# First projections and gate products of a gated DeltaNet layer, taken by pieces of x as they arrive

## The chip, the cores and the metric

The program runs on 8 cores of one Trainium2 chip. Each core is one set of engines: TensorE (PE) multiplies, VectorE (DVE) and ScalarE (ACT) work elementwise, GpSimd (POOL) does some of that too, and SyncE (SP) issues transfers. Each engine takes its instructions in the order in which they were written and waits on semaphores that other engines and transfers raise. The time of a run is that of the slowest core, in device microseconds (us).

## The reference

The input x has 1024 tokens of 1024 numbers. Layer 1 is a gated DeltaNet with 8 heads (x W is one projection of 4112 columns), layer 2 a sliding-window attention; each layer ends in a residual and a layer norm. Cut to what bears on this case:

```
q, k, v, z, beta_logit, a_logit = split(x @ w_in)      # q, k, v: 8 heads of 128; the last two: 8 columns each
q, k, v = silu(causal_conv(q, k, v, 4 taps)); q, k = l2norm(q), l2norm(k)
beta = sigmoid(beta_logit); g = -exp(a_log) * softplus(a_logit + dt_bias)
gc = cumsum(g) in each chunk;  decay = exp(gc_i - gc_j)
u, w = solve(I + tril(beta k k^T * decay), [beta v, beta k exp(gc)])
for each chunk:                                        # the scan
    v_new = u - w state;  o = (q exp(gc)) state + (q k^T * decay) v_new
    state = state * exp(gc_last) + (k exp(gc_last - gc))^T v_new
x = layernorm(alpha * x + (rmsnorm(o) * silu(z)) @ w_out)
```

## The kernel before, in words

Every core computes the output of 128 tokens and, for these, the whole scan over the 1024 tokens before their end. x and the weights are in float32 and are multiplied in three products: a number is cut into a rounded part and a rest (`act_hi`, `act_lo` for x, `w_hi`, `w_lo` for weights), and hi hi, lo hi and hi lo are added.

The projection has 24 tiles of 128 columns (k, v and q of each head). k and v are made for two halves b of 512 tokens, q for the last 260 tokens only: 40 groups. A group is 24 products (8 slices of 128 rows of x times three passes), written two at a time by `project(g, q)` (products at L822). The tiles come in the order of `TILE_ORDER`.

The start is written by hand. SP fetches x in 8 pieces (two row slices of 512 tokens, 512 KB; L628), four at a time, since pieces 4 to 7 use the buffers of the first four; ACT rounds a piece (`act_hi`, L1178); DVE takes the rest (`act_lo`, L1410). ACT's queue fetches the gate weights, 32 columns hi and lo cut out of the full matrix, and the first weight tiles (`w_raw`, L520, rounded at L551, rest at L560). `input_gates(b)` (L806) multiplies a half of x with the gate weights, 16 products, and then group 0 follows; after the second half's gate products groups 1 and 2. In them PE turns the gates (L852) and makes the running sums (L861, L862, L866); from these, a mask of decays is laid out on POOL (L751).

From there the order of every engine is made by `plan()`, a list scheduler: queues of steps, each with a cost and with what it waits for, and ranks of the queues where several could start. `START` is when its clock begins, and `FIRST` the number of groups written by hand. Steps that matter here: the key turns and key products (L875, L883), a head's triangular inverse, built in levels on PE (L911, L914, L934, L939 and L941, L945, L949) with DVE and ACT turning and copying between (L1561 to L1590 on DVE); the scan of a head, each chunk of which is a product with the state (L960), DVE's residual (L1598), a solve (L974), ACT's `v_new` (L1315), an update (L988) and DVE's state (L1609), for the last two chunks also a read-out (L983, L985); the query products (L892, L895); conv taps of a group on DVE (L1429) and its silu (L1446), behind the evacuation from PSUM by ACT (L1206); the output gate products (L837); and the output products (L1012). The values of a head are turned by DVE (L1561), go out to memory (`v_turn`) and come back, and are scaled on POOL (L757).

## Time and profile before

| | us |
|---|---|
| median of three runs | 521.1 |
| lowest, highest | 517.78, 521.31 |
| the profiled execution: its own time | 524.55 |
| its span on core 3, the slowest | 522.7 |
| spans of the 8 cores | 503.5 to 522.7 |
| PE, DVE, ACT, POOL busy | 465.9, 384.9, 262.0, 172.0 |

The time is that of a whole execution, the span runs from the first to the last instruction of a core. The busy times overlap. Waits stand in square brackets behind a row: the idle time of that engine just before it and what ended it. The granted clock is a mean over a stretch.

### The profile page before, as it was taken

How to read it: one execution, taken by the hardware profiler on the slowest of the kernel's cores; microseconds unless marked ns; L12 is line 12 of the kernel's file. 1: busy time of each engine (PE TensorE's matmuls, PEld its weight loads, DVE VectorE, ACT ScalarE, POOL GpSimd, SP SyncE). 2: the span in 40 equal slices, each digit the busy share in tenths (PEclk: the TensorE clock that was granted, in tenths of full speed). 3: DMA queues.
4: the chain of work that ended last, by engine and by line, in shares of the span. 5: the costliest groups of instructions: out<-in, count | busy, mean ns of one | idle time of the engine just before them, and what ended most of it. 6: DMA issues, size and time to landing. Idle time of an engine off the chain costs nothing.

```text
span 522.7 us, 11063 instructions; the slowest of 8 cores (503.5 to 522.7 us)
## 1 busy us (share of the span) xinstructions
PE 465.9 (89%) x4161; PEld 383.9 (73%) x4161; DVE 384.9 (74%) x767; ACT 262.0 (50%) x710; POOL 172.0 (33%) x324
## 2 busy tenths in 40 slices
PE   1899999799998897999999999789998896869983
PEld 0577888588887786888888789568777674757962
DVE  1767888678875786668878888886666658996864
ACT  2666755354663462365475475454352343747740
POOL 4001057360710650640550570460300002495710
PEclk9999999999999799699999999959897997998978
DMA  7813356726326307127517316735432844755311
GB/s 210 251 46 124 94 159 147 180 60 151 92 56 161 79 12 200 39 57 179 107 28 214 93 46 153 175 89 151 120 122 51 317 126 170 235 168 158 125 40 40
DMA packets 60837, 65.70 MB, mean 126 GB/s; under 512 B 38704, under 2 KB 45424, under 8 KB 60784
## 3 DMA queue, kind: packets, MB, share of 16 engines
q1 hardware_dynamic: 45904, 30.85, 22.9%
q10 hardware_dynamic: 14880, 34.15, 22.2%
q8 instruction: 33, 0.54, 0.5%
q14 instruction: 20, 0.16, 0.1%
HBM read 56.95 MB, written 6.98 MB: 122 GB/s over the span
## 4 chain that ended last, share of the span: by engine, by line
PE 67%; DVE 17%; DMA 8%; ACT 4%; issue 2%; ACTq 2%; DVEq 0%; POOL 0%; SPq 0%
PE ps L822 30%; PE ps L837 5%; DMA v_turn<-v_tok 4%; DVE w_lo L560 3%; DVE conv L1429 3%; PE ps L974 3%; PE ps L960 3%; PE ps L988 3%; PE ps L883 3%; PE ps L1164 3%; DMA k_dec<-in_xt 2%; PE ps L1012 2%; ACTq L537 2%; PE ps L806 2%; PE ps L1058 2%
## 5 line engine op out<-in xcount | busy, mean ns | idle before, releaser
L822 PE MATMUL ps<-act_hi,w_hi 128*128 128x512 f32 (+1 forms) x320 | 125.0, 391 | 0.0
L822 PE MATMUL ps<-act_lo,w_hi 128*128 128x512 f32 (+1 forms) x320 | 124.5, 389 | 0.0
L822 PE MATMUL ps<-act_hi,w_lo 128*128 128x512 f32 (+1 forms) x320 | 123.9, 387 | 0.0
L1429 DVE SCALAR_TENSOR_TENSOR conv<-xs,convw,conv 128x512 f32<-128x512 f32 (+1 forms) x120 | 91.5, 763 | 6.2 <-ACT xs L1210 4.5
L551 ACT ACTIVATE w_hi<-w_raw 128x512 fp32r<-128x512 f32 x132 | 76.2, 625 | 31.4 <-PE ps L837 11.4
L560 DVE TENSOR_TENSOR w_lo<-w_raw,w_hi 128x512 fp32r<-128x512 f32 x102 | 67.8, 699 | 14.7 <-ACT w_hi L551 14.5
L822 PEld LDWEIGHTS ps<-act_hi,w_hi 128*128 128x128 f32 x320 | 61.8, 193 | 8.6 <-issue 0.3
L822 PEld LDWEIGHTS ps<-act_hi,w_lo 128*128 128x128 f32 x320 | 61.6, 193 | 8.4
L822 PEld LDWEIGHTS ps<-act_lo,w_hi 128*128 128x128 f32 x320 | 61.8, 193 | 7.8
L757 POOL TENSOR_TENSOR v_tok<-v_tok,sc_rk 128x1024 f32<-128x1024 f32 x8 | 16.7, 2086 | 133.3 <-DMA v_tok<-v_turn 133.3
L777 POOL TENSOR_TENSOR rank<-inverse,blocks 128x24 f32<-128x24 f32 (+10 forms) x120 | 40.7, 339 | 50.9 <-DMA blocks<-blocks_in 32.5
L1315 ACT ACTIVATE v_new<-ps,sc_ssk 128x128 f32<-128x128 f32 x64 | 23.4, 366 | 63.9 <-PE ps L974 55.2
L560 POOL TENSOR_TENSOR w_lo<-w_raw,w_hi 128x512 fp32r<-128x512 f32 x30 | 40.9, 1397 | 30.2 <-ACT w_hi L551 30.2
L780 POOL TENSOR_TENSOR inverse<-inverse,rank 128x24 f32<-128x24 f32 (+10 forms) x120 | 40.3, 336 | 9.4
L1217 ACT ACTIVATE th<-conv 128x512 f32<-128x512 f32 (+1 forms) x40 | 23.4, 584 | 23.2 <-DVE conv L1429 15.2
L1206 ACT ACTIVATE conv<-ps,convw 128x512 f32<-128x512 f32 (+1 forms) x40 | 25.6, 640 | 14.8 <-PE ps L822 9.0
L1609 DVE SCALAR_TENSOR_TENSOR state<-state,sc_elast,ps 128x128 f32<-128x128 f32 x48 | 16.6, 345 | 21.7 <-PE ps L988 21.3
L1598 DVE SCALAR_TENSOR_TENSOR resid<-ps,sc_nexp,v_tok 128x128 f32<-128x128 f32 x56 | 19.4, 349 | 16.5 <-PE ps L960 16.1
L988 PE MATMUL ps<-v_new,k_dec 128*128 128x128 f32 x112 | 24.7, 307 | 5.2 <-ACT v_new L1315 5.2
L974 PE MATMUL ps<-resid,xT 128*128 128x128 f32 x112 | 24.6, 306 | 4.2 <-DVE resid L1598 4.2
L988 PEld LDWEIGHTS ps<-v_new,k_dec 128*128 128x128 f32 x112 | 20.5, 208 | 9.5 <-ACT v_new L1315 7.1
L974 PEld LDWEIGHTS ps<-resid,xT 128*128 128x128 f32 x112 | 20.4, 205 | 8.2 <-DVE resid L1598 5.6
(240 smaller groups left out, 942.6 us busy)
## 6 DMA issues: line engine op xcount, KB each, us to landing
w_raw<-in_w_tiles ACTq DMA_DIRECT2D x24, 512.0 KB, 4.3
w_raw<-in_wb SPq DMA_DIRECT2D x16, 512.0 KB, 4.6
blocks<-blocks_in SPq DMA_DIRECT2D x32, 128.0 KB, 3.8
v_turn<-v_tok ACTq DMA_DIRECT2D x8, 512.0 KB, 4.6
v_tok<-v_turn ACTq DMA_DIRECT2D x32, 128.0 KB, 3.9
w_raw<-in_wa ACTq DMA_DIRECT2D x8, 512.0 KB, 3.9
w_raw<-in_a_w_out ACTq DMA_DIRECT2D x8, 512.0 KB, 3.9
w_raw<-in_b_w_out SPq DMA_DIRECT2D x8, 512.0 KB, 3.9
```

What stands on the lines that cost most here:

```text
L551: act.activation(w_hi[ring_slot(n)][:, cut], w_raw[raw_slot(n)][:, cut], ACT.Copy).then_inc(S["s_whi"], 1)
L560: low = eng.tensor_tensor(w_lo[ring_slot(n)][:, cut], w_raw[raw_slot(n)][:, cut], w_hi[ring_slot(n)][:, cut].bitcast(F32), ALU.subtract)
L777: inner.next(pool.tensor_tensor(part, solved[:, :, 0:rows, m:m + 1].broadcast_to([P, 2, rows, w]), near[:, :, m:m + 1, m + 1:16].broadcast ...
L780: last = pool.tensor_tensor(solved[:, :, 0:rows, m + 1:16], solved[:, :, 0:rows, m + 1:16], part, ALU.add)
L822: mm = pe.matmul(ps[:, g % 2, 0:WIDTH[g]], lhs[:, k * P:(k + 1) * P], rhs[:, k, cols], start=(i == 0), stop=(i == GROUP - 1))
L837: mm = pe.matmul(ps[:, t, :], (act_hi, act_lo)[part][1][:, k, tokens], w, start=(k == 0 and i == 0), stop=(k == NK - 1 and i == PASSES - 1))
L974: pe.matmul(scan.y.rearrange("p (a i) -> p a i", a=4), xT[h % 2][:, c, :], rhs, start=True, stop=True).then_inc(S["s_y" + scan.tail], 1)
L988: pe.matmul(scan.su, k_dec[h % KEY_RING][:, c, :], scan.v_new, start=True, stop=True)\
L1206: act.activation(conv[b][:, :], ps[:, g % 2, CONV_K if kind == "q" else 0:WIDTH[g]], ACT.Copy, scale=convw[:, CONV_K - 1, tile:tile + 1])
L1217: act.activation(th[:, 0:conv[b].shape[1]], conv[b][:, :], ACT.Tanh).then_inc(S["s_th"], 1)
L1315: act.activation(scan.v_new, scan.y, ACT.Copy, scale=sc["cj"][:, h, b:b + 1])\
L1429: ins = dve.scalar_tensor_tensor(conv[b][:, :], xs[b][:, first:first + wide], convw[:, k, tile:tile + 1], conv[b][:, :], ALU.mult, ALU.add)
```

## The change

x is laid out so that a piece is contiguous for each row; the gate weights are an input of their own. Each of the 8 pieces of x has its own buffer (four that later hold keys and values, and four more: `k_dec[2]`, `k_dec[3]`, `nT[0]`, `nT[1]`), and SP fetches weight tile 0 before them. After each piece PE takes 4 gate products and 6 projection products of group b (b is the half), and between pieces it multiplies the identity by itself, 20 times before the first piece and 3 times after each but the last of a half. The gate's turns move to group 2 and its sums to group 3, a fourth group is written by hand, ACT and DVE take their start in another order, and the planner gets another tile order, other ranks and other costs for two numbers.

```diff
-    "k0 k1 v0 q0 v1 k2 v2 q1 k3 q2 v3 k4 "
-    "k5 v4 k6 q3 v5 q4 k7 v6 v7 q5 q6 q7").split()]
+    "k0 k1 v0 v1 k2 k3 q0 q1 v2 q2 k4 v3 "
+    "k5 q3 v4 v5 k6 q4 k7 v6 v7 q5 q6 q7").split()]
...
-FIRST = 3
-
-START, LATENCY = 31.0, (0.1, 0.31)
+FIRST = 4
+
+START, LATENCY = 21.5, (0.1, 0.31)
...
-              (("pe", "scan1 scan0 prep turn halo query level mm out"), ("act", "fetch scan1 decays level gate scan0 end values high query tanh prep sq1 sq0 tail"),
-               ("dve", "scan0 scan1 gate turn prep low tail query piece level"), ("pool", "all"), ("sp", "out into"))
+              (("pe", "scan1 query scan0 turn prep out halo level mm"), ("act", "values tanh scan0 end decays scan1 level prep fetch query high gate tail sq0 sq1"),
+               ("dve", "scan0 query level turn prep scan1 piece gate tail low"), ("pool", "all"), ("sp", "out into"))
...
-            add("sp", "into", ("decays", 0, 0), 2.4, ("dve", "piece", 1, CONV_K - 1))
+            add("sp", "into", ("decays", 0, 0), 10.0, ("dve", "piece", 1, CONV_K - 1))
...
-        x_raw = [flat8(k_dec[0]), flat8(k_dec[1]), flat_v[0], flat_v[1]]
+        x_raw = [flat8(k_dec[0]), flat8(k_dec[1]), flat_v[0], flat_v[1], flat8(k_dec[2]), flat8(k_dec[3]), flat8(nT[0]), flat8(nT[1])]
...
         def _(sp):
+            fetch_slice(sp, 0)
             for n in range(NK):
-                b, j = n // 4, n % 4
-                if n >= 4:
-                    sp.wait_ge(S["s_xlo"], n - 3)
-                sp.dma_start(x_raw[n % 4].rearrange("p (k n) -> p k n", k=2),
-                             xt[:, 2 * j:2 * j + 2, HALF * b:HALF * (b + 1)]).then_inc(s_x[n % 4], 16)
+                sp.dma_start(x_raw[n].rearrange("p (k n) -> p k n", k=2),
+                             xt[:, n // 4, 2 * (n % 4):2 * (n % 4) + 2, :]).then_inc(s_x[n], 16)
                 if n == 3:
                     sp.dma_start(convw[:, :, :], conv_in).then_inc(S["s_small"], 16)
-                    sp.dma_start(bias2[:, :, :], gate_bias.partition_broadcast(P)).then_inc(S["s_small"], 16)
-                    sp.dma_start(norm_g[:, :], a_norm_g.partition_broadcast(P)).then_inc(S["s_small"], 16)
+            sp.dma_start(bias2[:, :, :], gate_bias.partition_broadcast(P)).then_inc(S["s_rest"], 16)
+            sp.dma_start(norm_g[:, :], a_norm_g.partition_broadcast(P)).then_inc(S["s_rest"], 16)
...
         def _(pe):
-            def input_gates(b):
-                for k in range(NK):
-                    if k % 2 == 0:
-                        pe.wait_ge(S["s_xlo"], 4 * b + k // 2 + 1)
-                    for j in range(2):
-                        mm = pe.matmul(ps[0:32, 2 + b, :], wg[:, k, :], (act_hi, act_lo)[j][b][:, k, :],
-                                       start=(k == 0 and j == 0), stop=(k == NK - 1 and j == 1))
-                mm.then_inc(S["s_gates"], 1)
+            def input_gates(b, j):
+                pe.wait_ge(S["s_xlo"], 4 * b + j + 1)
+                for k in (2 * j, 2 * j + 1):
+                    for part in range(2):
+                        mm = pe.matmul(ps[0:32, 2 + b, :], wg[:, k, :], (act_hi, act_lo)[part][b][:, k, :],
+                                       start=(k == 0 and part == 0), stop=(k == NK - 1 and part == 1))
+                if j == 3:
+                    mm.then_inc(S["s_gates"], 1)
...
+            def keep_busy_first(times):
+                for _ in range(times):
+                    pe.matmul(ps[:, 4, 0:P], ident[:, :], ident[:, :], start=True, stop=True)
+
+            pe.wait_ge(S["s_const"], 3)
+            keep_busy_first(20)
             pe.wait_ge(S["s_wglo"], 1)
-            input_gates(0)
-            for q in range(0, GROUP, STEP):
-                project(0, q)
-            input_gates(1)
+            for b in range(2):
+                for j in range(4):
+                    input_gates(b, j)
+                    for q in range(3 * STEP * j, 3 * STEP * (j + 1), STEP):
+                        project(b, q)
+                    if j < 3:
+                        keep_busy_first(3)
+            g_all = sc["g"][:, :, :].rearrange("p h c -> p (h c)")
             for q in range(0, GROUP, STEP):
                 if q == 6:
-                    pe.wait_ge(S["s_const"], 3)
                     pe.wait_ge(S["s_gev"], 2)
...
                     mm.then_inc(S["s_gtr"], 1)
-                project(1, q)
-            g_all = sc["g"][:, :, :].rearrange("p h c -> p (h c)")
+                project(2, q)
             for q in range(0, GROUP, STEP):
...
                       .then_inc(S["s_gc"], 1)
-                project(2, q)
+                project(3, q)
...
             own = Link(act, S["s_act"])
-            act.dma_start(wg_raw[:, :, :], wa_rows[:, :, GATE_COL:GATE_COL + 2 * GH]).then_inc(S["s_wg"], 16)
-            fetch_slice(act, 0)
+            act.dma_start(wg_raw[:, :, :], wg_in).then_inc(S["s_wg"], 16)
             act.wait_ge(S["s_wg"], 16)
             act.activation(wg[:, :, 0:2 * GH], wg_raw[:, :, :], ACT.Copy).then_inc(S["s_wghi"], 1)
+            high_slice(act, 0)
             for n in range(NK):
                 b, j = n // 4, n % 4
-                act.wait_ge(s_x[n % 4], 16 * (n // 4 + 1))
-                act.activation(act_hi[b][:, 2 * j:2 * j + 2, :], x_raw[n % 4].rearrange("p (k n) -> p k n", k=2),
+                act.wait_ge(s_x[n], 16)
+                act.activation(act_hi[b][:, 2 * j:2 * j + 2, :], x_raw[n].rearrange("p (k n) -> p k n", k=2),
                                ACT.Copy).then_inc(S["s_xhi"], 1)
-                if n == 1:
+                if n == 2:
                     fetch_slice(act, 1)
-                if n == 3:
-                    high_slice(act, 0)
...
-            gates_out(0)
-            fetch_slice(act, 2)
             evacuate(0, 0)
             evacuate(0, 1)
-            gates_out(1)
+            fetch_slice(act, 2)
             gate_tanh(0)
             high_slice(act, 1)
+            gates_out(0)
+            gates_out(1)
+            fetch_slice(act, 3)
+            evacuate(1, 0)
+            evacuate(1, 1)
             act.wait_ge(S["s_gd"], 1)
...
             act.activation(gt[:, 6], gt[:, 5], ACT.Ln, bias=1.0).then_inc(S["s_ga"], 1)
-            evacuate(1, 0)
-            evacuate(1, 1)
-            fetch_slice(act, 3)
             gate_tanh(1)
...
                .then_inc(S["s_wglo"], 1)
+            low_slice(dve, 0)
             for n in range(NK):
...
                 cut = (slice(None), slice(2 * j, 2 * j + 2), slice(None))
-                dve.tensor_tensor(act_lo[b][cut], x_raw[n % 4].rearrange("p (k n) -> p k n", k=2),
+                dve.tensor_tensor(act_lo[b][cut], x_raw[n].rearrange("p (k n) -> p k n", k=2),
                                   act_hi[b][cut].bitcast(F32), ALU.subtract).then_inc(S["s_xlo"], 1)
                 if n == 3:
-                    low_slice(dve, 0)
-
-            dve.wait_ge(S["s_small"], 48)
-            dve.tensor_scalar(convw[:, :, :], convw[:, :, :], 0.5, None, ALU.mult).then_inc(S["s_cw"], 1)
+                    dve.wait_ge(S["s_small"], 16)
+                    dve.tensor_scalar(convw[:, :, :], convw[:, :, :], 0.5, None, ALU.mult).then_inc(S["s_cw"], 1)
+
+            dve.wait_ge(S["s_rest"], 32)
             own.next(dve.tensor_scalar(norm_g[:, :], norm_g[:, :], 0.5, None, ALU.mult))
...
                 piece(0, k)
+            low_slice(dve, 1)
+            piece(1, 0)
...
             dve.tensor_tensor(gt[:, 3], gt[:, 1], gt[:, 2], ALU.min).then_inc(S["s_gd"], 1)
-            low_slice(dve, 1)
+            piece(1, 1)
             dve.wait_ge(S["s_ga"], 3)
...
             own.next(dve.reciprocal(sc["beta"][:, :, :], gt[:, 7]))
-            for k in range(CONV_K - 1):
-                piece(1, k)
+            piece(1, 2)
             dve.wait_ge(S["s_gc"], 1)
...
-    shared = {"w_tiles": np.ascontiguousarray(tiles), "wa": wa, "a_w_out": w["a_w_out"][0],
+    gate_columns = wa[:, GATE_COL:GATE_COL + 2 * GH].reshape(NK, P, 2 * GH).transpose(1, 0, 2)
+    shared = {"w_tiles": np.ascontiguousarray(tiles), "w_gates": np.ascontiguousarray(gate_columns), "wa": wa, "a_w_out": w["a_w_out"][0],
...
-            "xt": np.ascontiguousarray(seen.T.reshape(NK, P, SEQ).transpose(1, 0, 2)),
+            "xt": np.ascontiguousarray(seen.T.reshape(NK, P, 2, HALF).transpose(1, 2, 0, 3)),
...
-    order = ("xt", "x_tok", "w_tiles", "wa", "a_w_out", "gate_bias", "conv", "norm_g", "wb", "b_w_out", "sinks",
+    order = ("xt", "x_tok", "w_tiles", "w_gates", "wa", "a_w_out", "gate_bias", "conv", "norm_g", "wb", "b_w_out", "sinks",
```

The planner's order moves steps along the engines. On PE at the end of the projections (L822 before, L820 after, 260 columns: groups of q; the other rows are the scan of heads 5 and 6 and head 6's inverse):

```order
L988 MATMUL ps<-v_new,k_dec 128x128
L822 MATMUL ps<-act_hi,w_lo 128x260
L822 MATMUL ps<-act_hi,w_hi 128x260
L822 MATMUL ps<-act_lo,w_hi 128x260
L822 MATMUL ps<-act_hi,w_lo 128x260
L960 MATMUL ps<-state,kT 128x128
L974 MATMUL ps<-resid,xT 128x128
L988 MATMUL ps<-v_new,k_dec 128x128
L934 MATMUL ps<-xr,nT 32x32 x16
L960 MATMUL ps<-state,kT 128x128
L974 MATMUL ps<-resid,xT 128x128
```

```order
L966 MATMUL ps<-state,kT 128x128
L980 MATMUL ps<-resid,xT 128x128 x2
L994 MATMUL ps<-v_new,k_dec 128x128
L989 MATMUL ps<-state,qT 128x128
L991 MATMUL ps<-v_new,aT 128x128
L994 MATMUL ps<-v_new,k_dec 128x128
L966 MATMUL ps<-state,kT 128x128
L898 MATMUL ps<-ident,qT 128x128 x2
L901 MATMUL ps<-qT,kT 128x128 x2
L835 MATMUL ps<-w_hi,act_hi 128x512
```

The first piece is the order of before, where the levels of head 6's inverse (L934 and on) follow the last projection product; the second is that of the change, from the last projection product on, with no level left between it and the first gate product (L835).

On DVE in the same place, head 6's levels against the conv taps of the last groups, before and after (L1429 and L1434 are conv taps, L1583 and L1589 the copies between levels):

```order
L1429 SCALAR_TENSOR_TENSOR conv<-xs,convw,conv 128x512
L1572 COPY xc<-ps 128x8x16
L1575 STREAM_TRANSPOSE xr<-xc 128x8x32
L1576 STREAM_TRANSPOSE xr<-xc 32x8x32
L1609 SCALAR_TENSOR_TENSOR state<-state,sc_elast,ps 128x128
L1446 SCALAR_TENSOR_TENSOR vT<-th,conv 128x512
L1598 SCALAR_TENSOR_TENSOR resid<-ps,sc_nexp,v_tok 128x128
L1429 SCALAR_TENSOR_TENSOR conv<-xs,convw,conv 128x256
```

```order
L1578 COPY xc<-ps 128x8x16
L1581 STREAM_TRANSPOSE xr<-xc 128x8x32
L1582 STREAM_TRANSPOSE xr<-xc 32x8x32
L1604 SCALAR_TENSOR_TENSOR resid<-ps,sc_nexp,v_tok 128x128
L1434 SCALAR_TENSOR_TENSOR conv<-xs,convw,conv 128x512 x3
L1615 SCALAR_TENSOR_TENSOR state<-state,sc_elast,ps 128x128
L560 TENSOR_TENSOR w_lo<-w_raw,w_hi 128x512
L1589 COPY xr<-ps 32x8x32
```

The copies of head 6's level stand ahead of the last v group's taps now and behind them before; the taps of the q groups (128x256) follow.

## Rows read from the trace of the kernel before

**Rows 1.** Stretches of core 3: PE, PEld, DVE, ACT, POOL busy, clock, DMA, GB/s.

```profile
0.00:11.50 11.50, 0.04 (x1) 0.07 (x2) 1.52 (x2) 2.54 (x3) 5.41 (x26) 1.00 0.73 206
11.50:20.40 8.90, 7.44 (x18) 2.85 (x19) 5.39 (x6) 5.43 (x7) 0.00 (x0) 1.00 0.89 279
...
42.00:333.00 291.00, 280.37 (x2960) 237.39 (x2958) 224.56 (x476) 154.97 (x476) 105.01 (x231) 0.96 0.46 113
333.00:352.00 19.00, 13.51 (x146) 10.68 (x147) 16.66 (x35) 8.66 (x25) 14.61 (x32) 0.63 0.43 119
352.00:389.00 37.00, 35.78 (x389) 29.82 (x389) 23.55 (x52) 15.12 (x39) 4.68 (x3) 0.92 0.45 129
389.00:400.30 11.30, 8.55 (x37) 6.75 (x35) 8.28 (x21) 4.52 (x12) 0.00 (x0) 0.70 0.26 83
400.30:432.30 32.00, 28.53 (x145) 23.11 (x144) 18.89 (x48) 12.68 (x28) 1.39 (x2) 1.00 0.59 189
```

**Rows 2.** Timeline of PE at the start: begin, duration, instruction, idle before.

```profile
14.80 0.63 PE L806 MATMUL ps<-act_hi,wg 128*32 128x512 f32 x1 [1.46 <-DVE act_lo L1410]
15.23 0.63 PE L806 MATMUL ps<-act_lo,wg 128*32 128x512 f32 x1
...
25.62 0.40 PE L806 MATMUL ps<-act_hi,wg 128*32 128x512 f32 x1
25.85 0.40 PE L806 MATMUL ps<-act_lo,wg 128*32 128x512 f32 x1
...
41.66 0.60 PE L875 MATMUL ps<-ident,kT 128*128 128x128 f32 x4
```

**Rows 3.** Timeline of ACT at the start.

```profile
8.80 0.31 ACT L1174 ACTIVATE wg<-state 128x128 fp32r<-128x128 f32 x1 [5.54 <-DMA state<-in_wa]
9.01 1.04 ACT L1178 ACTIVATE act_hi<-k_dec 128x1024 fp32r<-128x1024 f32 x1
```

**Rows 4.** DMA issues: out and in, queue, count, size, median us to landing.

```profile
w_raw<-in_w_tiles ACTq DMA_DIRECT2D x24, 512.0 KB, 4.3
...
state<-in_wa ACTq DMA_DIRECT2D x1, 64.0 KB, 8.0
...
cosr<-in_rope_cos SPq DMA_DIRECT2D x1, 64.0 KB, 1.8
```

**Rows 5.** Timeline of DVE, last piece of x.

```profile
24.87 1.23 DVE L1410 TENSOR_TENSOR act_lo<-v_tok,act_hi 128x1024 fp32r<-128x1024 f32 x1 [0.89 <-ACT act_hi L1178]
```

**Rows 6.** Timeline of ACT, evacuation of q7 in the hole.

```profile
349.80 0.47 ACT L1206 ACTIVATE conv<-ps,convw 128x256 f32<-128x256 f32 x1 [0.55 <-DVE qT L1446]
```

**Rows 7.** Timeline of PE, key products and the projection behind them.

```profile
46.67 1.06 PE L883 MATMUL ps<-kT 128*128 128x128 f32 x8
47.48 0.48 PE L822 MATMUL ps<-act_hi,w_hi 128*128 128x512 f32 x1
```

**Rows 8.** Timeline of POOL, first decay mask.

```profile
50.28 1.09 POOL L751 TENSOR_SCALAR_AFFINE_SELECT decay<-decay 128x1024 f32<-128x1024 f32 x1 [43.45 <-DMA decay<-gc_rows]
```

**Rows 9.** Timeline of PE, a level and two updates of a scan.

```profile
298.07 0.69 PE L934 MATMUL ps<-xr,nT 32*32 32x32 f32 x32
...
332.12 0.38 PE L988 MATMUL ps<-v_new,k_dec 128*128 128x128 f32 x2
...
334.83 0.49 PE L988 MATMUL ps<-v_new,k_dec 128*128 128x128 f32 x2 [0.46 <-ACT v_new L1315]
```

**Rows 10.** Timelines of DVE, POOL and PE: values of heads 0 and 6 to inverses.

```profile
158.74 1.24 DVE L1561 STREAM_TRANSPOSE v_tok<-vT 128x1024 f32<-128x1024 f32 x1
...
212.67 1.05 PE L911 MATMUL ps<-xr,nT 16*32 16x16 f32 x64
...
320.24 1.25 DVE L1561 STREAM_TRANSPOSE v_tok<-vT 128x1024 f32<-128x1024 f32 x1
...
333.77 2.43 POOL L757 TENSOR_TENSOR v_tok<-v_tok,sc_rk 128x1024 f32<-128x1024 f32 x1 [22.17 <-DMA v_tok<-v_turn]
...
364.26 0.72 PE L911 MATMUL ps<-xr,nT 16*32 16x16 f32 x64
```

More of the change, by code:

```diff
@@ L315, in wait, with hybrid_trunk @@
         self.eng.wait_ge(self.sem, self.n)
-def hybrid_trunk(nc, xt, x_tok_in, w_tiles, wa, a_w_out, gate_bias, conv_in, a_norm_g, wb, b_w_out, b_sinks,
+def hybrid_trunk(nc, xt, x_tok_in, w_tiles, wg_in, wa, a_w_out, gate_bias, conv_in, a_norm_g, wb, b_w_out, b_sinks,
                  ln_g, ln_b, rope_cos, rope_sin, mask_in, out):
@@ L487, in hybrid_trunk @@
         S = {n: sem(n) for n in names}
-        s_x = [sem(f"s_x{i}") for i in range(4)]
+        s_x = [sem(f"s_x{i}") for i in range(NK)]
         s_wraw = [sem(f"s_wraw{i}") for i in range(LATE_RAW)]
```

2 lines of the change are left out of this document (1 added, 1 removed).

## The prediction

> **What bounds the kernel now.** I read the table by stretches first [rows 1], because the mean over the span hides stages with different limits. Times are those of core 3, the slowest. From 42 to 333 us TensorE (PE) works 280.4 of 291.0 us at a granted clock of 0.96: it is the bound there, with 10.6 us to lose or win, while VectorE (DVE) works 224.6 of it, 77%. Two stretches differ. Up to 42 us the kernel starts: from 11.5 to 20.4 us PE has only 18 products, and their spacing is 0.43 us, against 0.23 us later [rows 2]: the lower of its two clock levels, 1.2 and 2.4 GHz (the 1.00 in the clock column of that stretch is no guide, the spacing is). And from 333 to 352 us, between the last projection product and the first output gate product, PE has 146 small instructions, a clock of 0.63, and DVE is at 16.7 of 19.0: there VectorE is the bound.
>
> The start is a chain of transfers. ScalarE (ACT) rounds the gate weights at 8.80 us after a wait for their transfer [rows 3]; that transfer, 64 KB in 64-byte rows, took 8.0 us, a 512 KB weight tile 4.3, while a 64 KB table with longer rows took 1.8 [rows 4]. In the second stretch the transfers run at 279 GB/s [rows 1], or 1.9 us for a piece of x (524 KB). PE starts its second piece at 14.80 after a wait of 1.46 on `act_lo` [rows 2]. The last piece's `act_lo` ends at 26.1 [rows 5] only because four pieces share buffers with the first four. The first three groups are done at 41.66 [rows 2]. In the hole at 333 DVE works at scan steps, levels of head 6's inverse and conv taps of q5 to q7 in turn. The gate products wait until q7 is evacuated, and that evacuation starts at 349.80, after a q piece on DVE [rows 6].
>
> **The change, part by part.**
>
> *Start.* Gate weights come in 512-byte rows, so about 2 us instead of 8.0 by the 64 KB table. Weight tile 0 goes first on SP's queue, x behind it. In the first 11.5 us 206 GB/s moved 2.37 MB [rows 1], which is 8.5 us at 279 GB/s, so the flow begins at about 3.0. At 1.9 us for each 524 KB the tile is there at 4.9, piece 0 at 6.8; ACT's rounding (1.04 [rows 3]) and DVE's difference (1.23 [rows 5]) follow: PE has it at about 9.0 (7.5 to 10; before, it had its first product within the last 0.04 us of the first 11.5 [rows 1]). The 20 identity products start when the identity is built, at about 2 us. Four 128x128 products took 47.48 - 46.67 = 0.81 us, 0.20 each [rows 7]; at half the clock 0.41. So 20 take 4 to 8 us and end at 6 to 10, at worst 1 us beyond the first piece; I charge nothing. Then 80 products (2 halves of 16 gate and 24 projection products) x 0.228 = 18.2, and 18 identity products x 0.20 = 3.6, on the path, because a piece takes PE 10 x 0.228 + 0.6 = 2.9 us and arrives every 1.9. The halves end at 9.0 + 21.8 = 30.8. Two more groups by hand are 2 x 24 x 0.229 = 11.0, with the gate's transposes and running sums, 0.6 each, in them: 43.0. Before, the fourth group would end at 41.66 + 24 x 0.229 = 47.15. **-4.2** (bounds: -9, if the first piece comes at 7.5 and the 18 identity products fall into waits; +2, if it comes at 11 and the first 20 products behind it have the 0.43 spacing, 4 us more). The gate chain moves the other way: its transposes come after six products of group 2, at 30.8 + 1.4 = 32.2; before, 42 products and 1.2 us of turns and sums lay between them and 41.66, so they were at 30.8. The decay mask on POOL, at 50.28 now [rows 8], comes at about 52. The projection groups that PE has between cover that; if not, it costs those 1.5 us. Bias and norm weights behind all x pieces on SP's queue: nothing, first needed by the gate chain. convw, behind piece 3, is doubled on DVE before piece 4: hidden unless it lands over 1.9 us late.
>
> *End of the projections.* (L6.0 is level 0 of head 6's inverse, S5.4 chunk 4 of head 5's scan, Q5 its query products.) The order moves head 6's four levels, two scan steps of head 5, the first of head 6 and Q5 ahead of the last projection product. The work in the hole is 19 products of 0.20, three blocks of about 0.7 (0.69 for one [rows 9]) and 0.5 of small ones: 6.3 us of TensorE work at full clock that took 19.0. Of this and of what follows it, 5.3 us go ahead: L6.0 to L6.3 2.6, Q5 0.8, S5.4, S5.5, S6.0 and a part of S6.1 1.9. They cost **+5.3** there, since PE is the bound. Between the last projection product and the first gate product 12 products stay, 2.4 us, and two scan steps; a step took 334.83 - 332.12 = 2.7 us at the 1.00 clock [rows 9]. With q7's last piece and its evacuation (0.47, [rows 6]) about 5 us are left of 19.0 (3.5 if only two steps count, 9 if DVE is still behind): **-14.0**.
>
> *Behind it.* The gate phase from 352 to 389 keeps its 37 us. The gap up to the first output product, 11.3 us [rows 1], becomes about 13: 4.3 steps of 2.7 of head 7 alone, with no other work between them (9 to 17): **+1.7**. In the output phase PE idles 32.0 - 28.5 = 3.5 us, and about 1 us of scan products moves ahead of it; eleven output products come after the last scan step instead of four, and none has to wait: **-4.5** (-5.5 to 0).
>
> *New waits in the projections.* All scans sit some 9 to 10 us earlier against the projections from head 3 on. For the values of a head to become the next one's inverse takes 44.0 us at the end (320.24 to 364.26, no wait there), and 53.9 (158.74 to 212.67) where 60 pairs of projection products lie between [rows 10], so 0.9 us per pair. The order leaves 54 pairs for head 3's inverse, 63 for head 4's and 59 for head 6's: 48.6 us at least against 44.0. From the end of scan 1 to the start of scan 3 29 pairs remain of 54, 26 us, against 16.0 from the turned values to the scaled ones on POOL (320.24 to 336.2 [rows 10]). All hold with a few us to spare, so I put **+3** for steps that now wait on DVE (0, if none does; 25, if DVE, at 77% over the stretch, falls behind as in the hole).
>
> Sum: -4.2 + 5.3 - 14.0 + 1.7 - 4.5 + 3 = -12.7. The profiled execution took 524.55, so 511.9; it lies 3.45 above the median of the runs, so on that 521.1 - 12.6 = **508.5 us**.
>
> One rule of the Trainium skill speaks against the start. What the rows show is that the spacing fell from 0.43 to 0.23 after 8.9 us of products [rows 2]; none shows what identity products do to it. The Trainium skill, "TensorE: Matmul & The Clock Gate", section "Part 4: PE-mode transpose", says that transposes against an identity don't bring the full clock; these are plain products, but of the same operands. By that rule the identity work earns nothing; without it, the sum above stands.
>
> **Rivals.**
> *The identity products don't raise the clock.* The section just named would have it so. Then the first 20 products behind 9.0 run at 0.43: 20 x 0.20 = 4.0 us more, 512.5. For it: no row shows plain identity products raising it. Against: other 128x128 products keep it, 0.20 apart at 46.67. Chance 0.10.
> *Only the start gains.* DVE falls behind by as much as the hole gives back: the steps moved ahead wait, PE idles in the projection stretch where it idles 10.6 now. -4.2 remains, 517. For it: DVE was at 88% in the hole, and its work is not made less. Against: with projection products in the queue between the steps, a step that waits no longer stops PE alone. Chance 0.19.
> *VectorE is the bound earlier.* State steps of heads 3 to 5 queue behind conv pieces, PE stops at each, and the clock falls as in the hole, where 6.3 us of work took 19.0. So 10 us of work in that state cost 20. To end over 1% slower it must eat the sum without its waits, 15.7, and 5.2 more: 20.9, which 10.5 us of TensorE work in that state would cost; at 12 us it is 24 - 15.7 = +8.3, 529. For it: three scans' steps 9 us earlier, 29 pairs where 54 were. Against: DVE has 66 us free there. Chance 0.13.
> *Forecast:* 0.58.
>
> **How the numbers follow.** A measurement of this kernel tells 1%, 5.2 us, from no change, so faster means under 515.9. The forecast and the first rival are faster, 0.68; only the start is the same, 0.19; the third is slower, 0.13. The forecast's own range runs from 499, with the start at its best (4.8 less), a hole of 3.5 (1.5 less) and no new wait (3 less), to 514, with a hole of 9 (4 more) and 1.5 of further waits. With the rival of 517 and its spread the range is 499 to 520, which leaves the slower case and some ends out.
>
> **What would show it.** First gate product at about 9.0 with 0.23 spacing; the fourth group's last product at about 43; the gap from the last projection to the first gate product about 5 us with a clock near 1 and DVE no longer full; output phase without idle time; waits on `resid` and `v_new` from 100 to 330 us no longer than now. Wrong if the spacing at 9 us is 0.43, if the hole keeps over 9 us, or if PE's idle time in the projections is over 15 us.

## The result: slower, where faster was forecast

The changed kernel took 530.25 us (median of four runs, 527.49 to 532.78), the kernel before 521.2 us on the same chip; the ratio is 1.0192, with a 95% interval of 1.0119 to 1.0265. The forecast was 508.5, with a range up to 520. In some executions of either kernel the cores of one die ran at a lower clock and took longer; the medians are over all executions, the ratios and their intervals leave those out. The profiled execution of the change took 527.49, the fastest of its runs, and that of before 524.55, above all of its timed runs; the two traces therefore show only 3 of the 9 us. Lines of a profile are of one core; the numbers of the table and of the account at the end are means over the 8 cores of a trace, where nothing else is said.

### The profile page after: what moved, and what is told of

It reads as the page before. It is cut to its first block, busy times and chain, and to the rows that moved or that the text cites. A ratio compares the mean times of both kernels' runs of the same rounds, so it can differ in the third digit from the quotient of the medians.

```text
span 525.8 us, 11214 instructions; the slowest of 8 cores (507.8 to 525.8 us)
## 1 busy us (share of the span) xinstructions
PE 467.2 (89%) x4237; PEld 390.7 (74%) x4237; DVE 382.2 (73%) x767; ACT 261.5 (50%) x710; POOL 179.9 (34%) x324
## 4 chain that ended last, share of the span: by engine, by line
PE 57%; DMA 14%; DVE 13%; POOL 5%; issue 3%; SPq 3%; ACT 2%; ACTq 1%; DVEq 0%; POOLq 0%
PE ps L820 26%; DMA xc<-blocks_out 4%; DMA w_raw<-in_a_w_out 3%; PE ps L835 3%; PE ps L1018 3%; PE ps L1170 2%; POOL rank L775 2%; POOL inverse L778 2%; PE ps L980 2%; DVE w_lo L560 2%; PE ps L889 2%; PE ps L994 2%; PE ps L966 2%; PE ps L1064 2%; PE ps L803 1%
## 5 line engine op out<-in xcount | busy, mean ns | idle before, releaser
L820 PE MATMUL ps<-act_hi,w_hi 128*128 128x512 f32 (+1 forms) x320 | 124.7, 390 | 0.3 <-DVE w_lo L560 0.3
L820 PE MATMUL ps<-act_hi,w_lo 128*128 128x512 f32 (+1 forms) x320 | 124.9, 390 | 0.0
L820 PE MATMUL ps<-act_lo,w_hi 128*128 128x512 f32 (+1 forms) x320 | 123.6, 386 | 0.0
L1434 DVE SCALAR_TENSOR_TENSOR conv<-xs,convw,conv 128x512 f32<-128x512 f32 (+1 forms) x120 | 92.1, 767 | 19.7 <-ACT xs L1214 18.0
L820 PEld LDWEIGHTS ps<-act_hi,w_hi 128*128 128x128 f32 x320 | 61.8, 193 | 9.0 <-DVE w_lo L560 0.5
L820 PEld LDWEIGHTS ps<-act_hi,w_lo 128*128 128x128 f32 x320 | 61.7, 193 | 8.2
L820 PEld LDWEIGHTS ps<-act_lo,w_hi 128*128 128x128 f32 x320 | 61.7, 193 | 7.7
L775 POOL TENSOR_TENSOR rank<-inverse,blocks 128x24 f32<-128x24 f32 (+10 forms) x120 | 46.4, 386 | 59.9 <-DMA blocks<-blocks_in 45.2
L560 POOL TENSOR_TENSOR w_lo<-w_raw,w_hi 128x512 fp32r<-128x512 f32 x30 | 41.1, 1400 | 34.7 <-ACT w_hi L551 34.7
L778 POOL TENSOR_TENSOR inverse<-inverse,rank 128x24 f32<-128x24 f32 (+10 forms) x120 | 41.8, 348 | 9.4
L1210 ACT ACTIVATE conv<-ps,convw 128x512 f32<-128x512 f32 (+1 forms) x40 | 25.6, 639 | 13.2 <-PE ps L820 11.3
L994 PE MATMUL ps<-v_new,k_dec 128*128 128x128 f32 x112 | 23.1, 290 | 8.8 <-ACT v_new L1319 8.8
L994 PEld LDWEIGHTS ps<-v_new,k_dec 128*128 128x128 f32 x112 | 19.6, 196 | 12.7 <-ACT v_new L1319 10.3
L1604 DVE SCALAR_TENSOR_TENSOR resid<-ps,sc_nexp,v_tok 128x128 f32<-128x128 f32 x56 | 19.1, 346 | 13.0 <-PE ps L966 12.6
L1250 ACT ACTIVATE ps<-ps 128x128 f32<-128x128 f32 x64 | 17.2, 268 | 19.9 <-DVE k_dec L1502 19.9
L980 PE MATMUL ps<-resid,xT 128*128 128x128 f32 x112 | 23.3, 296 | 2.2 <-DVE resid L1604 2.2
```

The source lines that it names most:

```text
L560: low = eng.tensor_tensor(w_lo[ring_slot(n)][:, cut], w_raw[raw_slot(n)][:, cut], w_hi[ring_slot(n)][:, cut].bitcast(F32), ALU.subtract)
L775: inner.next(pool.tensor_tensor(part, solved[:, :, 0:rows, m:m + 1].broadcast_to([P, 2, rows, w]), near[:, :, m:m + 1, m + 1:16].broadcast ...
L778: last = pool.tensor_tensor(solved[:, :, 0:rows, m + 1:16], solved[:, :, 0:rows, m + 1:16], part, ALU.add)
L820: mm = pe.matmul(ps[:, g % 2, 0:WIDTH[g]], lhs[:, k * P:(k + 1) * P], rhs[:, k, cols], start=(i == 0), stop=(i == GROUP - 1))
L980: pe.matmul(scan.y.rearrange("p (a i) -> p a i", a=4), xT[h % 2][:, c, :], rhs, start=True, stop=True).then_inc(S["s_y" + scan.tail], 1)
L994: pe.matmul(scan.su, k_dec[h % KEY_RING][:, c, :], scan.v_new, start=True, stop=True)\
```

## The profile after

The head of the page and the stretches of the slowest core (core 1; columns as in [rows 1]):

```profile
span 525.8 us, 11214 instructions; the slowest of 8 cores (507.8 to 525.8 us)
PE 467.2 (89%) x4237; PEld 390.7 (74%) x4237; DVE 382.2 (73%) x767; ACT 261.5 (50%) x710; POOL 179.9 (34%) x324
...
10.75:45.40 34.65, 34.65 (x178) 26.98 (x179) 19.30 (x37) 17.12 (x28) 0.00 (x0) 1.00 0.38 122
45.40:60.00 14.60, 8.60 (x42) 7.28 (x41) 11.04 (x21) 7.89 (x27) 3.17 (x2) 0.77 0.34 112
60.00:338.40 278.40, 270.68 (x3034) 230.14 (x3033) 220.57 (x477) 149.96 (x461) 117.23 (x244) 0.98 0.45 111
338.40:342.00 3.60, 3.01 (x25) 2.63 (x24) 3.57 (x10) 2.43 (x8) 2.98 (x8) 1.00 0.30 111
342.00:389.50 47.50, 39.67 (x403) 32.71 (x402) 25.52 (x60) 16.74 (x47) 8.29 (x13) 0.86 0.42 114
389.50:407.40 17.90, 7.56 (x28) 5.03 (x26) 10.51 (x23) 5.80 (x12) 0.00 (x0) 0.66 0.81 253
407.40:435.40 28.00, 28.00 (x129) 23.23 (x128) 17.47 (x42) 12.74 (x26) 1.39 (x2) 0.92 0.36 112
```

The hole of 19.0 us in [rows 1] is 3.6 us here, and from 10.75 to 45.4 us PE never stands still. But three stretches are new or longer. From 45.4 to 60 us PE works 8.6 of 14.6 us at a clock of 0.77; the gate phase took 47.5 us on this core (40.8 as a mean of the 8) instead of 37; and the gap up to the first output product 17.9 instead of 11.3, with the transfers at 253 GB/s. PE at the start (the answer to [rows 2]; for each row its begin, duration, and in brackets the wait before it):

```profile
1.73 6.74 PE L842 MATMUL ps<-ident 128*128 128x128 f32 x40 [1.73 <-POOL ident L724]
10.75 0.39 PE L803 MATMUL ps<-act_hi,wg 128*32 128x512 f32 x1 [2.28 <-DVE act_lo L1415]
10.98 0.40 PE L803 MATMUL ps<-act_lo,wg 128*32 128x512 f32 x1
...
34.55 0.68 PE L859 MATMUL ps<-ident,vT 32*128 32x32 f32 x8
...
45.40 1.03 PE L881 MATMUL ps<-ident,kT 128*128 128x128 f32 x8
48.06 1.16 PE L889 MATMUL ps<-kT 128*128 128x128 f32 x8 [1.63 <-ACT ps L1250]
53.59 2.08 PE L889 MATMUL ps<-kT 128*128 128x128 f32 x8 [4.37 <-ACT ps L1250]
...
55.89 0.63 PE L820 MATMUL ps<-act_lo,w_hi 128*128 128x512 f32 x1
56.31 0.63 PE L820 MATMUL ps<-act_hi,w_lo 128*128 128x512 f32 x1
...
57.17 0.40 PE L820 MATMUL ps<-act_lo,w_hi 128*128 128x512 f32 x1
57.40 0.40 PE L820 MATMUL ps<-act_hi,w_lo 128*128 128x512 f32 x1
```

The 20 identity products are the 40 of L842, since a product of this form leaves two records. The spacing behind them is 0.23 us from the first product on, on this core and on six others. Core 0 waited longer for the first piece, and its first eight products are 0.43 apart:

```profile
11.43 0.60 PE L803 MATMUL ps<-act_hi,wg 128*32 128x512 f32 x1 [3.63 <-DVE act_lo L1415]
11.83 0.63 PE L803 MATMUL ps<-act_lo,wg 128*32 128x512 f32 x1
```

On core 1 the gate's turns (L859) come at 34.55. Then the key turns of head 0 (L881, 8 of them with nothing between), two steps of key products (L889) that wait 6.0 us together, and projection products that are 0.42 to 0.43 apart up to 57.17, about half the clock, and 0.23 from there on. ACT in that stretch: it makes the squares that the key products wait for (L1250) only when DVE has scaled these keys (`k_dec`), and the evacuations of groups 2 and 3 (L1210), which free PE's two banks, stand behind them:

```profile
46.79 0.26 ACT L1250 ACTIVATE ps<-ps 128x128 f32<-128x128 f32 x1 [2.32 <-DVE k_dec L1502]
...
48.95 0.67 ACT L1210 ACTIVATE conv<-ps,convw 128x512 f32<-128x512 f32 x1
...
52.31 0.26 ACT L1250 ACTIVATE ps<-ps 128x128 f32<-128x128 f32 x1 [2.21 <-DVE k_dec L1502]
...
54.05 0.67 ACT L1210 ACTIVATE conv<-ps,convw 128x512 f32<-128x512 f32 x1
```

Head 0's decays, on POOL and ACT:

```profile
52.38 1.51 POOL L749 TENSOR_SCALAR_AFFINE_SELECT decay<-decay 128x1024 f32<-128x1024 f32 x1 [45.13 <-DMA decay<-gc_rows]
...
68.55 1.87 ACT L1264 ACTIVATE decay<-decay,sc_ngc 128x128 f32<-128x128 f32 x6
```

The mask comes at 52.4, as forecast from [rows 8], but ACT uses it only at 68.55, behind the evacuations of groups 4 and 5 in its order. How the change moved the stages (begin of the first or last product of a kind on PE, or length, in us, and how many projection products had begun, each worked out from the trace as the mean of the 8 cores; a q product counts 260/512):

| | before | change | start_only | order_only | gates_first |
|---|---|---|---|---|---|
| gate's turns | 30.6 | 35.1 | 35.6 | 30.5 | 28.6 |
| waits on PE, 42 to 60 us | 0.4 | 6.0 | 4.1 | 0.8 | 1.4 |
| projection products by 32 us | 34 | 43 | 43 | 34 | 54 |
| projection products by 60 us | 137 | 110 | 114 | 137 | 147 |
| head 0's inverse, first product | 96.2 | 112.0 | 101.5 | 104.4 | 93.2 |
| head 7's inverse, first product | 357.0 | 355.9 | 360.4 | 351.2 | 350.4 |
| last projection product | 325.7 | 339.3 | 330.0 | 334.2 | 319.7 |
| hole up to the gate products | 19.5 | 3.7 | 18.8 | 3.7 | 19.1 |
| gate phase | 35.6 | 40.8 | 36.6 | 40.3 | 34.7 |
| gap up to the output products | 11.5 | 17.2 | 11.4 | 18.0 | 11.6 |
| output phase | 32.8 | 27.2 | 33.8 | 27.1 | 35.1 |
| first product of layer 2's projections | 431.9 | 435.8 | 437.3 | 430.9 | 426.7 |
| time against before (ratio) | | 1.019 | 1.017 | 0.996 | 0.994 |

## The experiments

**The two halves of the change apart.** The start with the planner's settings of before, then the settings with the start of before:

```diff
 start_only (the changed kernel with)
-    "k0 k1 v0 v1 k2 k3 ..."; START 21.5; ranks of the change; ("decays", 0, 0), 10.0
+    "k0 k1 v0 q0 v1 k2 ..."; START 31.0; ranks of before; ("decays", 0, 0), 2.4
 order_only (the kernel before, with FIRST = 3, and)
-    "k0 k1 v0 q0 v1 k2 ..."; START 31.0; ranks of before; ("decays", 0, 0), 2.4
+    "k0 k1 v0 v1 k2 k3 ..."; START 21.5; ranks of the change; ("decays", 0, 0), 10.0
```

> The changed kernel's start written by hand (pieces, identity products, fourth group), with the tile order, the ranks, the 2.4 for the decays and the START of the kernel before, so the steps behind the start stand in the order of before. In the changed kernel's trace (core 1) the hand-written part ended at 45.4 us, in before's (core 3) the same point lies at about 47.2. Theory O (the loss is in the new order, the start itself gains a little): 517 to 521, 0 to 4 under before, the hole of 19 us between the last projection product and the first gate product still there. Rival S (the new start is what loses, because ACT and DVE reach head 0's first steps later): 526 or more, and the key products of head 0 wait at 48 to 60 us as in the changed kernel (6.0 us).

> The kernel before with its own start, and only the planner's settings of the change: tile order, ranks, 10.0 for the decays, START 21.5. Theory O: the loss comes with it, 526 to 533; the first product of head 0's inverse, at 96 us in before and 112 in the change, comes at 110 or later here too, and the hole of 19 us is about 4. Rival S: at most 518, since the hole is gone and nothing of the new start is in it.

start_only: 532.95 us against 522.14, ratio 1.0169 (1.0059 to 1.0279). order_only: 522.8, ratio 0.9964 (0.9897 to 1.0031). My first theory (O) fell: the order, whose traces showed the long gate phase and gap, costs nothing in all, since it also takes the hole away; the start, with more products done at 32 us, loses. Rival S missed too where it wanted the order at 518 or less: what the order wins in the hole is gone again behind it. The key products of start_only (core 0):

```profile
51.31 1.16 PE L889 MATMUL ps<-kT 128*128 128x128 f32 x8 [2.52 <-ACT ps L1250]
...
56.07 1.16 PE L889 MATMUL ps<-kT 128*128 128x128 f32 x8 [2.16 <-ACT ps L1250]
```

**Two edits to the change where its trace looked worst.**

```diff
 decays_early
-            add("sp", "into", ("decays", 0, 0), 10.0, ...
+            add("sp", "into", ("decays", 0, 0), 2.4, ...
 hold_loads (SP, ahead of layer 2's loads)
             wait_updated(sp, GH - 2)
+            sp.wait_ge(S["s_ohi"], 1)
```

> The changed kernel with one number back at its value of before: the planner counts 2.4 instead of 10.0 for the first decays. In the changed kernel ACT made the decay exponentials of head 0 at 68.6 us, though their mask was done at 53.9: in ACT's order they stand behind the evacuations of groups 4 and 5. Theory D (head 0's inverse comes 15 us late by that place in ACT's order, and every later head with it): the exponentials at 54 to 58, the first product of head 0's inverse at 96 to 102, the last head's first product (353 to 362 in the change) 8 to 12 earlier, and the time 516 to 522. Rival T (the loss is at the end, where ACT waits for the output weights): the time stays at 527 to 531, although the inverse comes earlier.

> The changed kernel with one more wait on SP's queue: the loads for layer 2 (x, norm weights, four weight slices) start only when the first output rows have been turned. In the change they start at 384.5, in before at 402.5, while ACT fetches the output weights; there ACT waited 3.5 and 5.3 us for these weights (core 1), with the scan's v_new behind it, and from the last gate product to the first output product it took 15.6 to 19.5 us on the 8 cores against 10.8 to 11.7 before. Theory T (the transfers collide): that gap falls to 11 to 13, time 5 us less than the change, about 524 to 526. Rival D: the gap is set by head 7's scan steps and by when its inverse comes; it stays at 15 or more and the time within 2 us of the change.

decays_early: 532.43, ratio 1.0129 (1.0027 to 1.0231) to before, so no better than the change as far as these runs tell; theory D wanted 516 to 522. Head 0's inverse came 10 us earlier (101.7), as said, and the last projection product no earlier (342.7). hold_loads: 530.4, ratio 1.0122 (1.0065 to 1.018). The gap fell from 17.2 to 12.8, as theory T had it (12.6 to 13.2 on the 8 cores), but the output phase grew from 27.2 to 31.9 and layer 2's first product stayed at 435.8, so the time of theory T, 524 to 526, did not come.

**What in the start loses: the gate's chain or the key products.** gates_first takes the last two pieces' gate products ahead of the rest of group 1, takes the rest of group 1 from q = 12 with the gate's turns at q = 18, the sums at q = 12 of group 2, and leaves the fourth group to the planner. ScalarE copies the gates out before it does the gate's tanh, and evacuates group 1 behind the gates' exponentials:

```diff
 gates_first (start_only with)
-FIRST = 4
+FIRST = 3
-            for b in range(2):
-                for j in range(4):
-                    ...
-                    if j < 3:
-                        keep_busy_first(3)
+            for b, j in ((0, 0), (0, 1), (0, 2), (0, 3), (1, 0), (1, 1)):
+                input_gates(b, j)
+                for q in range(3 * STEP * j, 3 * STEP * (j + 1), STEP):
+                    project(b, q)
+            input_gates(1, 2)
+            input_gates(1, 3)
...
 kk_late (start_only with)
+PE_PLAN = moved(PE_PLAN, ("KK", 0, 0), ("mm", 4, 12))
+PE_PLAN = moved(PE_PLAN, ("KK", 0, 1), ("mm", 5, 8))
```

> The run with the new start and the old order took 533 us: the start loses, not the order. In its trace PE has 42 projection products done at 32 us against 32 in before, but 110 against 138 at 60 us. Theory G: the gate's chain (its turns on PE at 34.6 us in the change, 30.8 in before; then DVE, ACT, the running sums, the scales of the first keys) sets when ACT and DVE come to head 0's keys and to the evacuations of groups 2 and 3, and PE, which has two banks for groups, can't use its lead. Here the second half's gate products come as soon as their pieces are there: after two pieces of half 1 the last 8 of them stand ahead of the remaining 12 projection products, the turns follow at about 28, the sums at about 33 (three groups, no identity products between pieces, ACT and DVE in an order like before's). Theory G: turns at 27 to 29, no key product waits over 1 us, 138 products or more at 60 us, time 515 to 520. Rival Q (key products without projection products between them stop PE, whatever the gates do; or the new loads themselves cost something later): key products at 45 to 56 us wait 4 us or more again, time 525 or more.

> The new start with the old order (533 us), with one step moved on PE alone: head 0's two key products stand 12 and 32 projection products later (in group 4 and in group 5). Theory Q (they stop PE because nothing stands between them): the 2.3 to 5.0 us of waits at 47 to 60 us go, about 135 products are done at 60 us, and the time falls to 523 to 527. Theory G: groups 4 and 5 wait for their banks instead, since ACT's evacuations of groups 2 and 3 stand behind the gate's chain and the keys; at 60 us no more than 115 products are done, and the time stays at 530 to 535.

> The same start under the planner's settings of the change. The order alone left the time of before unchanged (522.8 against 522.1), so theory G expects the same as of the run before it, 515 to 521; if the late first decays in the order (10.0) decide, as they stand behind evacuations on ACT, nothing of the earlier gates arrives and it is 522 or more.

gates_first: 520.53 against 524.0, ratio 0.9943 (0.9893 to 0.9993). That is half a us above the range of theory G, and the interval ends just below 1, but it is the only edit to the start that pays, and it turns start_only's loss into a small gain. Its PE (core 3):

```profile
28.08 0.69 PE L858 MATMUL ps<-ident,vT 32*128 32x32 f32 x8
...
36.53 0.60 PE L880 MATMUL ps<-ident,kT 128*128 128x128 f32 x4
...
41.08 0.60 PE L880 MATMUL ps<-ident,kT 128*128 128x128 f32 x4
41.51 1.06 PE L888 MATMUL ps<-kT 128*128 128x128 f32 x8
...
46.16 1.16 PE L888 MATMUL ps<-kT 128*128 128x128 f32 x8 [1.27 <-ACT ps L1249]
```

The key turns now stand apart, with projection products between, 9 us earlier than in the change. kk_late: 532.37, ratio 1.0174 (1.0063 to 1.0285), as theory G said for the time (with 120 products by 60 us it lies between theory G's 115 and theory Q's 135). Its wait only changed its place: the key products wait no more, and group 4's first product waits for ACT's evacuation of group 2, which stands behind the gates and head 0's keys (core 0; L830 is the projection here):

```profile
51.70 0.47 PE L830 MATMUL ps<-act_hi,w_hi 128*128 128x512 f32 x1 [3.96 <-ACT xs L1224]
...
56.11 1.05 PE L899 MATMUL ps<-kT 128*128 128x128 f32 x8
```

So key products that find no cover are not the cause by themselves. gates_first changes several things at once, though: the gates' place on PE, the order of ACT and of DVE, no products between the pieces, and the fourth group back with the planner. Taking the products between the pieces out of the change, with the 20 first ones, is worth about 1 us (no_identity, below); how the rest is shared among the others, no run shows.

gates_first_order: 530.33, ratio 1.0114 (1.0024 to 1.0204); theory G's 515 to 521 missed. The early gates arrive (key turns at 37.4, 146 products by 60 us), and yet head 0's inverse starts at 104.3: ACT's decays stand at 60.46 in this order and at 49.52 in gates_first (core 3 of each, gates_first_order second):

```profile
49.52 1.87 ACT L1263 ACTIVATE decay<-decay,sc_ngc 128x128 f32<-128x128 f32 x6 [0.70 <-DVE w_lo L560]
```

```profile
60.46 1.86 ACT L1263 ACTIVATE decay<-decay,sc_ngc 128x128 f32<-128x128 f32 x6
```

So the order and the start do not add. From 60 us to its last projection product PE stands 13.9 us here, 7.0 of them before first products of inverses (waiting for DVE's `xr`), against 9.1 and 3.3 in order_only: PE comes earlier, and the inverses, at 104 in both, do not. With the late decays and POOL's order changed together (gates_first_both, below) PE stands 8.8 us and the time is level with before.

**The identity products.** All 38 taken out of the change, and the 20 first ones out of gates_first (which has no others):

```diff
 no_identity (the changed kernel)
-            keep_busy_first(20)
-                    if j < 3:
-                        keep_busy_first(3)
 gates_first_cold
-            keep_busy_first(20)
```

> The changed kernel without its 38 products of the identity with itself. In the change they end at 8.5 us before the first piece's products, whose spacing is 0.23 from the first on, and the 18 between the pieces take 0.59 us for every 3, 3.5 in all. If the identity products bring the full clock, the first products here have 0.43 spacing up to about 19 us, as in before up to 20.4: 4 us lost and 3.5 not spent, the halves' end within 1 us of the change's 32.9, time within 2 us of the change. If they bring nothing, the spacing is 0.23 here too and the halves end 3 us earlier.

> The start with the gates first, without the 20 products of the identity with itself before the first piece. In the change without any of them the time moved by 1 us. Here nothing hides a slow first stretch: if they bring the full clock, the first products have 0.43 spacing up to 18 to 20 us, the halves end 2 to 4 us later, the turns come at 30 to 32 instead of 28.2, and the time is 522 to 524. If they bring nothing, turns at 28 and 520 to 521.

no_identity: 529.23, ratio 1.0136 (1.0081 to 1.0191), about 1 us under the change, its turns 1.4 us earlier. gates_first_cold: 524.44, ratio 1.0063 (1.002 to 1.0105), where gates_first had 0.9943; the turns come at 30.1 instead of 28.6. The first products of no_identity (core 0):

```profile
11.84 0.63 PE L803 MATMUL ps<-act_lo,wg 128*32 128x512 f32 x1
12.27 0.63 PE L803 MATMUL ps<-act_hi,wg 128*32 128x512 f32 x1
...
15.25 0.40 PE L820 MATMUL ps<-act_hi,w_lo 128*128 128x512 f32 x1
15.48 0.39 PE L803 MATMUL ps<-act_hi,wg 128*32 128x512 f32 x1
```

Without identity products the first nine are 0.43 apart here (7 to 14 on the 8 cores, 11 on the mean), then 0.23; with them all are 0.23 apart on seven cores of the change. So the 20 bring the clock where the first piece comes soon enough, worth 11 x 0.2 = 2.2 us, and the 18 between the pieces, 3.5 us, more than eat it. Where the gates come first, the 1.5 us count. The ratio moved by 0.012, about 6 us, four times that delay; no run shows where the rest comes from.

**Where the gain of the hole went.** In the change POOL scales head 6's values before it makes head 7's inverse, and ACT stands before the output weights with the scan's v_new behind it (core 1; POOL, PE, PE, ACT):

```profile
328.76 2.74 POOL L755 TENSOR_TENSOR v_tok<-v_tok,sc_rk 128x1024 f32<-128x1024 f32 x1 [19.98 <-DMA v_tok<-v_turn]
...
360.03 1.05 PE L917 MATMUL ps<-xr,nT 16*32 16x16 f32 x64 [6.66 <-DVE xr L1575]
...
398.15 0.80 PE L994 MATMUL ps<-v_new,k_dec 128*128 128x128 f32 x2 [3.09 <-ACT v_new L1319]
...
403.37 0.63 ACT L551 ACTIVATE w_hi<-w_raw 128x512 fp32r<-128x512 f32 x1 [5.28 <-DMA w_raw<-in_a_w_out]
```

```diff
 after_scale (the change), gates_first_scale (gates_first): POOL and its queue in the planner
-                scale_values(h)
+                for late in {6: (), 7: (6, 7)}.get(h, (h,)):
+                    scale_values(late)
 after_scale_hold: after_scale with hold_loads
 gates_first_both: gates_first_order with 2.4 for the decays and the scaling moved
 gates_first_both_hold: gates_first_both with hold_loads
```

> The changed kernel with POOL's two last heads in another order: the scaling of head 6's values comes after head 7's inverse, in the program and in the planner. In the change's trace POOL stands 20.0 us before that scaling (328.8 us), waiting for the values to come back from memory, and head 7's inverse, whose blocks are there at about 318, starts behind it; the first product with it comes at 360, after a wait of 6.7 us on PE. Theory H (what the order gained between the last projection product and the first output gate product, 15.7 us, is given back behind it because head 7's inverse comes no earlier, 356.8 against 357.0 as medians of the cores): the first product of head 7's inverse at 345 to 350, the wait before it gone, the last output product at 420 to 424 instead of 429.9, time 521 to 525. Rival W (the output weights' transfers set the end, ACT waiting for them): the inverse comes earlier, the last output product stays at 428 to 431 and the time at 528 to 532.

> The change with both edits of its end: head 6's values scaled after head 7's inverse, and layer 2's loads held until the first outputs are turned. Alone the one brought head 7's inverse from 356.8 to 351.7 and ended in a wait of 9.1 us of the scan's update for v_new (ACT standing before output weights, core 0), the other shortened the gap to the first output product from 18.5 to 13.3; neither moved the time. Theory B (each hides the other: the end waits both for head 7's inverse and for the output weights): the gap 12 or less, the last output product at 420 to 425, time 522 to 526. Rival P (the last projection product, at 339 to 344 against 325.5, carries the end, and these two only move idle time about): the last output product at 426 or later, time 528 or more.

after_scale: 530.91, ratio 1.0202 (1.0141 to 1.0263). Head 7's inverse came at 350.7 instead of 355.9 and its wait is gone, but the last output product stayed at 430.1 (428.2 in the change), and the longest wait is now for ACT (core 0), as rival W had it:

```profile
405.91 0.80 PE L996 MATMUL ps<-v_new,k_dec 128*128 128x128 f32 x2 [9.08 <-ACT v_new L1321]
```

after_scale_hold: 529.74, ratio 1.0131 (1.0026 to 1.0237). The gap is 8.3 us and the last output product at 427.9, where theory B wanted 420 to 425. Rival P stands: with both limits gone the end still follows the last projection product, at 343.2. From it to layer 2's first product it takes 93.7 us here, 96.5 in the change and 106.2 in before.

> The start with the gates first (520.5 us, 3.5 under before) with the same change of POOL's order for heads 6 and 7. PE's order has head 7's inverse almost where it was (one output gate step earlier), and PE did not wait there; theory H therefore expects little here: 517 to 521. If POOL's place in the order cost something that the waits on PE don't show, 513 to 516.

> The gates first, the tile order and ranks of the change with 2.4 for the first decays, and head 6's scaling after head 7's inverse. With the change's 10.0 the same start took 530 us and the first head's inverse came at 104 us, ACT making the decays at 60.5 instead of 49.5. If the late decays and the late inverse of head 7 are what the order loses, the first inverse comes at 92 to 96, the last at 340 to 345, and the time is 508 to 514; if the order loses in the stretch of the projections whatever these do (its steps wait on VectorE), the last projection product stays at 336 or later and the time at 520 or more.

> The gates first, the change's order with 2.4 for the first decays, head 6's scaling after head 7's inverse (519.5 us, its gap to the first output product 16 us), with layer 2's loads held as well. Theory B: the gap falls to 11 or 12, the time to 514 to 517, below the 516.9 of the same start in the old order or level with it. Rival P: the time stays at 518 to 521, since the last projection product stays at 335.

gates_first_scale: 516.91 against 521.81, ratio 0.9933 (0.9889 to 0.9977), against 0.9943 without the moved scaling, so the scaling is worth nothing that these runs can tell; it is a version that beats both kernels, the one before by 0.7%. gates_first_both: 519.45, ratio 0.9998 (0.9955 to 1.0042): head 0's inverse at 94.1 and head 7's at 343.5, as theory expected, but the last projection product at 333.9 against 319.7 in gates_first, and the time missed 508 to 514. gates_first_both_hold: 518.35, ratio 0.996 (0.9908 to 1.0012); the gap is 8.7, the time lies between the two forecasts and decides neither.

## Why the prediction was wrong

- **First piece at 9.0 us (7.5 to 10).** 11.1. The identity products were done by 8.5; on core 1 PE then waited 2.3 us for `act_lo`. Piece 0 landed at about 8.3 there, not 6.8. By then 1.66 MB had been moved (75, 295 and 250 GB/s up to 3.0, 5.5 and 8.3 us), where the weight tile, piece 0 and the gate weights are 1.11: transfers queued behind piece 0 had a share. The gate weights took 4.5 us and not 2, but were rounded at 5.33, ahead of the piece. A term of the sum, missed by 2 us.
- **Full clock from the first product.** 0.23 us on seven cores of eight; on core 0, after a wait of 3.63 us, the first eight are 0.43 apart. The rival in which the identity products don't raise it is out. The Trainium skill, "TensorE: Matmul & The Clock Gate", section "Part 4: PE-mode transpose", says that transposes don't count for the clock; these are ordinary products with the same operands, and the trace shows that they do. No run here shows transposes alone.
- **The fourth group done at 43.0, -4.2.** 45.4 to 46.0: of 4.2 us 1 to 2 were left.
- **"The projection groups that PE has between cover that; if not, it costs those 1.5 us."** This is the step that failed. The turns came 4.5 us later, not 1.4. Nothing covers them: PE has two banks for groups, ACT and DVE free them in an order in which the gates and head 0's keys come first, and the fourth group, of which in before 18 products lie between the two key turns, was already done by hand. PE stood 6.0 us, then ran at half the clock for a while. By 60 us 27 products fewer were done, 27 x 0.228 = 6.2 us lost where 4.2 were to be won. gates_first shows the cause by undoing it, together with the changes beside it that are named above: turns 7.0 us earlier than in start_only, 33 products more by 60 us, and 1.0169 becomes 0.9943.
- **+5.3 moved ahead and +3 of new waits.** From 60 us to the last projection product it took 279.3 us against 265.7, 13.6 more; less the 6.2 that were late at 60 us, 7.4, where 8.3 were forecast. That the two agree is chance: PE stands 8.2 us in that stretch in the change and 8.1 in before, so the new waits are nothing, and the work moved ahead costs 7.4 and not 5.3. VectorE did not become the bound there (220.57 of 278.4 us on core 1): the rival with the right sign has another mechanism.
- **Hole -14.0.** -15.8; right in size.
- **Gate phase unchanged, gap +1.7, output phase -4.5.** +5.2, +5.7, -5.6. The two first were mis-sized, by 9.2 us together, nearly as much as the start (10.4). I had taken head 7's inverse to come as early as PE wanted it; it came at 355.9 against 357.0. And I had not followed what SP does when head 6's scan ends earlier: layer 2's loads started at 384.5 instead of 402.5 (the slowest core of each), beside the output weights. Each shows in the trace; taking them away moved idle time and not the end.

Sum up to layer 2's first product, by these rows: 13.6 - 15.8 + 5.2 + 5.7 - 5.6 + 0.9 = +4.0, where -12.7 was forecast. The two halves say the same in runs: the start alone was forecast at -4.2 and came out at +1.7% (8.8 us), the order alone at +5.3 + 3 - 14.0 + 1.7 - 4.5 = -8.5 and came out level. The rival in which only the start gains had it the other way round. None of the three signs of being wrong showed: the spacing was 0.23, the hole 3.6, and PE's idle time in the projections 6.0 + 7.7 = 13.7 us on core 1. Left open: why the runs lie 9 us apart and the traces 3; and which part of gates_first pays.

## What to carry to other kernels

When a stage is moved ahead on one engine, count what that engine has done at two or three later times: here it was 9 products ahead at 32 us and 27 behind at 60. A lead is worth as much as the buffers let it be used, and the chain that frees the buffers (here gates, ScalarE, VectorE) should be served first. Work that a planner had put between two dependent steps is gone when it is written by hand ahead of them: the planner's order keeps the steps and loses their cover. Here cover alone, put back between the key products, did not help (kk_late): the banks behind them were still full.

## What the hardware showed

Products of the identity with itself bring TensorE to its upper level: with 20 of them (6.74 us on core 1), the products behind them are 0.23 us apart from the first one, even after a wait of 2.28; without them the first nine are 0.43 apart (core 0 of no_identity). After a wait of 3.63 us (core 0 of the change) the first eight are 0.43 apart although the 20 had run. After 4.37 us of waiting for the second key product the projection products came 0.42 to 0.43 apart again, from 55.89 to 57.17, and then 0.23.
